# Sums of squares of x by four column groups of TensorE, and a weight ring of 19 slots beside 4 KB of descriptor space

### What does this kernel compute?

```python
def rms_norm(x, g):
    xf = x.astype(jnp.float32)
    y = xf * lax.rsqrt(jnp.mean(xf * xf, axis=-1, keepdims=True) + EPS)
    return (y * g.astype(jnp.float32)).astype(x.dtype)

# D_MODEL = 2048, SEQ = 512, D_FF = 5632
h = rms_norm(x, norm1_g[l])
proj = h @ w_in[l]
# ... three attentions on slices of proj, o is 2048 wide
x = x + o @ w_out[l]
h = rms_norm(x, norm2_g[l])
g, u = jnp.split(h @ w_up[l], 2, axis=-1)
g = causal_dwconv(g, conv_w[l], conv_b[l])
x = x + (jax.nn.gelu(g, approximate=False) * u) @ w_down[l]
```

### Which lines change?

1. POOL adds no squares any more. `x_sq` becomes a ring of 8 slices. A new step ("sumsq", part) in PE's order, after quarter 1 of tile 1, quarter 0 of tile 3, quarter 3 of tile 6 and quarter 0 of tile 10, multiplies four slices by a 128x32 matrix of 1/32 (`share`), slice g into the PSUM rows 32g to 32g+31, four column groups; the four parts accumulate. Each part waits for its four squares.
2. The step "ss" moves from 12.25 to 11. In it ACT first copies the bank to `ss_rows` in SBUF (a new 128x512 copy, behind the rounding of tile 15), then PE makes the same four matmuls with the column of ones. "rstd1q" moves from 13.75 to 12.75.
3. The program is built with 4096 bytes per partition for the descriptors of POOL's DMAs. Before, the argument was left at its default of 16384. The 12288 bytes are three tiles more: the ring has 19 slots, 20 at the start, 49 in all.

```diff
+SQ_RING = 8
+COL_GROUPS = 4
...
-    put(12.25, ("ss",))
-    put(13.75, ("rstd1q",))
+    for part, at in enumerate((1.25, 3, 6.75, 10)):
+        put(at, ("sumsq", part))
+    put(11, ("ss",))
+    put(12.75, ("rstd1q",))
...
+    share = tensor("share", [P // COL_GROUPS], F32, place(P // COL_GROUPS * 4))
...
-    x_sq = tensor("x_sq", [2, TT, 2, P], F32, keys_at)
-    x_sum = tensor("x_sum", [TT, 2, P], F32, keys_at + 8192)
+    x_sq = tensor("x_sq", [SQ_RING, TT, P], F32, keys_at)
+    ss_rows = tensor("ss_rows", [SEQ], F32, keys_at + 18432)
...
-            if kind == "xsplit" and step[1] % 2 and step[1] > 1:
-
-                j = step[1] // 2
-                pool.wait_ge(x_squared, 2 * j + 2)
-                first = x_sq[:, 0] if j == 1 else x_sum[:]
-                if j > 1:
-                    pool.wait_ge(x_summed, j - 1)
-                nc.gpsimd.tensor_tensor(x_sum[:], first, x_sq[:, j % 2], ALU.add).then_inc(x_summed, 1)
...
-                if j >= 2:
-
-                    act.wait_ge(x_summed, max(j - 2, 1))
-                nc.scalar.activation(x_sq[:, j % 2, :, k % 2, :], x_raw[:, :, k, :], ACT.Square).then_inc(x_squared, 1)
+                if k >= SQ_RING:
+
+                    act.wait_ge(sq_summed, (k - SQ_RING) // COL_GROUPS + 1)
+                nc.scalar.activation(x_sq[:, k % SQ_RING], x_raw[:, :, k, :], ACT.Square).then_inc(x_squared, 1)
...
+            elif kind == "ss":
+                act.wait_ge(sq_summed, KT // COL_GROUPS)
+                copy(ss_rows[:], bank[uses[("ss",)][0][0]][:], ss_rows_ready)
...
+            elif kind == "sumsq":
+                part = step[1]
+                pe.wait_ge(x_squared, COL_GROUPS * (part + 1))
+                acc = bank[uses[("ss",)][0][0]]
+                for g in range(COL_GROUPS):
+                    rows = slice(P // COL_GROUPS * g, P // COL_GROUPS * (g + 1))
+                    ins = nc.tensor.matmul(acc[rows, :], share[:], x_sq[:, (COL_GROUPS * part + g) % SQ_RING].rearrange("p t r -> p (t r)"),
+                                           start=part == 0, stop=part == KT // COL_GROUPS - 1)
+                ins.then_inc(sq_summed, 1)
...
-    nc = bacc.Bacc("TRN2", target_bir_lowering=False, num_devices=CORES)
+    nc = bacc.Bacc("TRN2", target_bir_lowering=False, num_devices=CORES, dynamic_dma_scratch_size=4096)
```

More of the change, by code:

```diff
@@ L269, in trunk_kernel @@
     uses = shared_uses(steps)
+    assert uses[("ss",)][0][1] is None
     nth, seen = {}, {}
@@ L1234, in _ @@
                 continue
-            if step in uses and not with_consts:
+            if (step in uses or kind == "sumsq") and not with_consts:
                 pe.wait_ge(consts, 1)
@@ L1248, in _ @@
                                      start=True, stop=True).then_inc(shared_full, 1)
+            elif kind == "sumsq":
[7 more added lines that the diff above has]
+                ins.then_inc(sq_summed, 1)
             elif kind == "ss":
-                pe.wait_ge(x_summed, PAIRS)
+                pe.wait_ge(ss_rows_ready, 1)
                 for t in range(TT):
-                    ins = nc.tensor.matmul(bank[shared][:, t:t + 1], x_sum[:, t, 0, :], ones[:], start=True, stop=True)
+                    ins = nc.tensor.matmul(bank[shared][:, t:t + 1], ss_rows[:, t * P:(t + 1) * P], ones[:], start=True, stop=True)
                 ins.then_inc(shared_full, 1)
```

14 lines of the change are left out of this document (6 added, 8 removed).

### Where does the old version spend its time?

How to read it: one execution, slowest core, us unless ns; L and a number is a source line. 1 busy time by engine, 2 the same in 40 slices (tenths; PEclk the granted TensorE clock), 3 DMA queues, 4 the chain that set the end, 5 groups by cost and what they waited for, 6 DMA issues and landing times.

```text
span 696.1 us, 7021 instructions; the slowest of 8 cores (688.5 to 696.1 us)
## 1 busy us (share of the span) xinstructions
PE 639.7 (92%) x2628; PEld 323.4 (46%) x2628; DVE 247.9 (36%) x437; ACT 219.8 (32%) x380; POOL 85.5 (12%) x78
## 2 busy tenths in 40 slices
PE   4989999999999989999999999999999986777676
PEld 3778877777657567663333333333333321111111
DVE  4985458974396787870111001100111000000000
ACT  5855344344655877751111101111011100000000
POOL 3481000041164540000000000000000000000000
PEclk9998999999999998999999999999999999999999
DMA  7999434555658899999999999999999999999996
GB/s 215 303 312 334 141 129 135 182 159 179 178 192 255 254 300 338 310 338 337 318 342 318 329 342 319 339 330 325 341 316 338 341 313 334 329 333 342 319 338 206
DMA packets 60635, 198.49 MB, mean 285 GB/s; under 512 B 6918, under 2 KB 13846, under 8 KB 60536
## 3 DMA queue, kind: packets, MB, share of 16 engines
q1 hardware_dynamic: 60042, 196.47, 86.0%
q0 software_dynamic: 560, 1.58, 1.3%
HBM read 197.46 MB, written 0.57 MB: 284 GB/s over the span
## 4 chain that ended last, share of the span: by engine, by line
PE 67%; DMA 23%; POOL 3%; DVE 2%; issue 2%; SPq 2%; ACT 2%; POOLq 0%; ACTq 0%
PE bank L1203 22%; DMA w_raw<-in_w_down 19%; PE bank L1139 11%; PE bank L1124 9%; PE bank L1126 9%; PE bank L1125 9%; POOL x_sum L644 2%; DMA x_raw<-in_xT 2%; DMA bias<-bias_dram 2%; PE bank L1330 1%; PE bank L1356 1%; PE bank L1226 1%; SPq L563 1%; PE bank L1312 1%; DVE w_lo L929 1%
## 5 line engine op out<-in xcount | busy, mean ns | idle before, releaser
L1203 PE MATMUL bank<-w_raw,x2T 128*66 128x512 f32 x352 | 155.4, 594 | 0.0
L929 DVE TENSOR_TENSOR w_lo<-w_raw,w_hi 128x1024 fp32r<-128x1024 f32 (+1 forms) x104 | 126.7, 1232 | 46.1 <-ACT w_hi L718 45.6
L1139 PE MATMUL bank<-w_raw,gated 128*64 128x512 f32 x352 | 93.4, 617 | 34.9 <-DMA w_raw<-in_w_down 33.6
L1124 PE MATMUL bank<-w_hi,acts_hi 128*128 128x512 f32 (+2 forms) x304 | 120.4, 396 | 4.8 <-DVE w_lo L929 4.6
L718 ACT ACTIVATE w_hi<-w_raw 128x1024 fp32r<-128x1024 f32 (+1 forms) x104 | 105.9, 1031 | 53.0 <-PE bank L1126 52.0
L1126 PE MATMUL bank<-w_hi,acts_lo 128*128 128x512 f32 (+2 forms) x304 | 116.9, 385 | 0.0
L1125 PE MATMUL bank<-w_lo,acts_hi 128*128 128x512 f32 (+2 forms) x304 | 116.7, 384 | 0.0
L1203 PEld LDWEIGHTS bank<-w_raw,x2T 128*66 128x66 f32 x352 | 47.3, 138 | 97.4 <-issue 97.2
L1139 PE MATMUL bank<-w_raw,x2T 128*64 128x512 f32 x352 | 80.4, 598 | 0.0
L1095 DVE SCALAR_TENSOR_TENSOR conv<-bank,conv_par,conv 128x64 f32<-128x64 f32 x88 | 18.9, 278 | 160.8 <-ACT conv L878 160.4
L1139 PEld LDWEIGHTS bank<-w_raw,gated 128*64 128x64 f32 x352 | 19.1, 135 | 108.0 <-DMA w_raw<-in_w_down 78.0
(11 more groups left out here) (169 smaller groups left out, 460.7 us busy)
## 6 DMA issues: line engine op xcount, KB each, us to landing
w_raw<-in_w_up SPq DMA_DIRECT2D x176, 512.0 KB, 18.9
w_raw<-in_w_down SPq DMA_DIRECT2D x87, 512.0 KB, 18.9
w_raw<-in_w_in SPq DMA_DIRECT2D x64, 512.0 KB, 7.5
w_raw<-in_w_out SPq DMA_DIRECT2D x32, 512.0 KB, 9.5
x_raw<-in_xT SPq DMA_DIRECT2D x7, 512.0 KB, 12.2
w_raw<-in_w_ckv SPq DMA_DIRECT2D x8, 328.0 KB, 12.4
resid<-in_xq POOLq DMA_DIRECT2D x1, 528.0 KB, 10.1
x_raw<-in_xT SPq DMA_DIRECT2D x2, 256.0 KB, 5.1
```

The costliest lines, as they stand in the source:

```text
L929: v.tensor_tensor(w_lo[slot][:, :, 0:m], w_raw[slot][:, :, 0:m], wide(w_hi[:, i % HI_RING, :, 0:m]), ALU.subtract).then_inc(lo_ready, 1)
L1124: nc.tensor.matmul(o, l_hi, r_hi, start=start, stop=False)
L1139: ins = nc.tensor.matmul(bank[b][OWN * k:OWN * (k + 1), :], lhs(k), w_raw[slot_of[i]][:, k, :], start=first, stop=last)
L1203: ins = nc.tensor.matmul(bank[b][0:ROWS, :], x2T[:, 2 * j + part, :], w_raw[slot_of[i]][:, part, :], start=j == 0 and part == 0, stop=j == ...
```

### How long did it take before?

| what | value |
|---|---|
| time, two runs | 696.11 and 710.88 us, median 703.5 |
| the profiled execution | 697.93 us, span of its slowest core 696.1 us |
| spans of the 8 cores | 688.5 to 696.1 us |
| PE, ACT, DVE, POOL busy | 92%, 32%, 36%, 12% |
| moved by DMA | 198.49 MB, mean 285 GB/s |

### What was expected?

PE and slot-limited loads were taken to set the pace first, w_down's loads the end: 697.93 - 4.7 (slots) - 1.9 (PE) = 691.3 us. Forecast band 688.5 to 694.5 us at 0.60; full range 685 to 701.5 us.

### Did it help?

New time over old: 0.9882, so faster.

| | before | after |
|---|---|---|
| time, median | 697.74 us | 688.92 us |
| ratio after / before, same chip | | 0.9882 (0.9867 to 0.9896) |
| profiled execution: time, span of the slowest core | 697.93, 696.1 us | 687.82, 686.0 us |
| spans of the 8 cores | 688.5 to 696.1 us | 679.4 to 686.0 us |
| PE, ACT, DVE, POOL busy | 92%, 32%, 36%, 12% | 93%, 32%, 34%, 9% |

The change is worth 1.2%, some 8.3 us of 700. That is within 2%, as forecast, and a little more than the 0.95% forecast (691.3 of 697.93 us). Three of the eight executions of the kernel before (710.88, 711.46 and 741.25 us) and one of the nine of the changed one (738.16 us) are slower than the rest, and the ratio is that of the others.

A forecast was written before the change was run, and what follows sets the result against it.

The forecast's parts named there:

- The two regimes and the slots: Loads wait for free slots first, then the queue stays full; three more slots save 4.7 us at the end.
- A sumsq at 1.05 us: On PE, four column groups run side by side, eight records in two rounds, so each sumsq costs 1.05 us.
- Rival A: The four groups don't run side by side: 694.7 us as pairs, 701.5 us if each matmul stands alone; chance 0.13.
- DVE freed from POOL, the front sooner by 1.7 us: Without POOL's additions PE's waits ahead of tiles 1 and 3 shrink; first quarter of tile 3 done at 22.6, not 24.3 us.
- The new wait at sumsq 1: In tile 3 PE waits some 2.1 us for the square of slice 7, from 22.6 to 24.75 us.
- rival C: PE gains more, by slice 6 landing sooner or no wait at sumsq 1, and a shorter "ss" wait: 688.2 us; chance 0.15.
- "ss": In tile 11 PE waits 1.1 us for ACT's copy, then four small matmuls take 0.9 us: 2.0 us added.
- The clock: From 52 to 60 us PE's clock is at 1.00, no longer half speed, which had lost 2.4 us.
- Rival D: The new 2.1 us wait lowers the clock in tiles 3 to 5, up to 2.4 us: 693.7; within the forecast's 0.60.
- The balance at the front: On PE 7.5 us go and 5.6 us are added, so it is 1.9 us sooner from tile 13 on.
- Rival E: Descriptor space is short, so a bias load that PE's attention waits for doubles: 700.2 us; chance 0.05 with the rest.
- rival B: The slots give nothing and only PE's 1.9 us are left: 696.0 us; chance 0.07.

The follow-up runs named there:

- the fourth kernel of the first section: The changed kernel with every buffer 12288 bytes higher, which leaves 16 ring slots, descriptor space still 4096 bytes: 698.72 us, 0.9955 of the kernel before.

### Why was the prediction right, and where it missed?

**The two regimes and the slots.** Right in kind: the end is set by w_down's loads, the rate in w_up is the same 331 GB/s, and slots alone move the end. The size was given as 4.7 us and "can't be more". The slots alone measured 6.1 us (5.0 to 7.1), 5.6 us by another pair, 1.4 to 1.6 us each in the kernel with 14. So 1.58 us a slot is a fair price, but the word "can't" was too strong for three of them. The lead in bytes at 312 us is 3.0 tiles, 4.7 us, as said, and the five-slot step measures less and not more a slot, so the excess is likely scatter. PE's waits for w_down were to fall by 4.7 us in all. From the end of w_up to the last tile PE has 35.0 us of gaps before and 32.6 after (mean of the 8 cores), and the stretch is shorter by 4.2 us: the stretch moved by nearly what was said, the recorded gaps by half of it. Why the gaps give only half is not shown.

**A sumsq at 1.05 us.** Right: 1.06 and 1.07 us, two rounds of four that start together. The rows with two groups did carry over to four. The Trainium skill (TensorE: Matmul & The Clock Gate, "The mechanism") has matmuls start and end in program order. By the prediction's strict reading of it a sumsq was to be 1.9 us. That figure was itself too low, as its five rounds of 0.43 us and the entries make 2.4 us for four groups as for two. The trace has 1.06 us. It does not tell which record belongs to which matmul, so it speaks against that reading and not against the rule. The estimate from the ratio for three groups (the same page of the Trainium skill, "Measured speedup vs the span model") was 1.3 us, also above the trace. Rival A fell, and the kernel with one group shows its far end: 3.62 us a sumsq, and the whole gain gone.

**DVE freed from POOL, the front sooner by 1.7 us.** Right in mechanism: with the additions put back, DVE's steps are slow again and PE is at sumsq 1 later by 1.1 us. The prediction had PE there at 22.6 us, and it was there at 22.4 us on core 0 and at 22.6 us on the mean. Right too that most of this is lost again behind it. What the prediction did not see is that POOL's lateness at "ss" comes in good part from the same contention: 5 of the 13.21 us of the earlier trace rows are one addition held up while DVE ran.

**The new wait at sumsq 1: the term that missed most.** It was to be 2.1 us, and is 0.77 us on core 0 and 0.73 us on the mean. The step read: slice 6 starts on ACT at 22.31 us, "the change doesn't move it". That was the landing of one load on one core in one execution. On core 5 of the same execution before, ACT's timeline has:

```profile
20.96 0.72 ACT L718 ACTIVATE acts_hi<-x_raw,par 128x512 fp32r<-128x512 f32 x1 [0.16 <-DMA x_raw<-in_xT]
```

1.35 us sooner than on core 0, which was the latest of the eight (20.81 to 22.31 us). After, it is 20.32 to 21.74 us. In the fourth kernel of the first section it lies between 20.66 and 23.50 us, and there PE waits 2.70 us on core 0. So the wait exists as described, its size goes by the core and the execution, and the prediction took a late landing as fixed. It is half of rival C, which I gave 0.15. A smaller miss stands beside it: sumsq 2 was to find its squares ready, with PE there at 35 us. PE was there at 33.5 us and waited 0.21 us, on three other cores 0.3 to 0.5 us, and 1.79 us on core 0 when the changed kernel ran again.

**"ss".** A wait of 1.1 us was said and 0.80 us measured; the four small matmuls take 0.92 us, to 48.66 us, where 0.9 was said. Right.

**The clock.** Right: 1.00 from 52 to 60 us, and 1.00 on all eight cores from 20 to 28 us, around the new wait. Rival D fell. What half clock costs was seen again where POOL kept the sums.

**The balance at the front.** 1.9 us was said, 2.4 us measured on the mean of the cores, 3.7 us on core 0 (63.4 against 59.8 us). Tile 16 was to start near 61 us and starts at 59.35 us. Of the 1.8 us by which core 0 is better than said, the shorter waits at sumsq 1 and "ss" give 1.3 and 0.3. The sum was made for core 0, where the clock was lowest before (granted 0.59 from 52 to 60 us, 0.62 to 0.80 on the other seven), so less was there to be won on the others. Over kernels and chips the gain at tile 15 is 1.2 to 2.4 us, around the forecast of 1.9.

**Descriptor space.** Right at nothing. Rival E fell, and so did rival B.

**What was not in the sum at all.** The pace of the products. Tiles 16 to 66 without 51 and 53, whose length varies from core to core in every kernel, take 162.7 or 162.8 us in each of the five kernels with a pace of 5.55 us and 160.7 or 160.8 us in all those with 5.44 or 5.45: 2.0 us. With it the sum is 4.7 + 2.0 + 1.2 to 2.4, so 7.9 to 9.1 us, and the ratio says 8.3 us (7.3 to 9.3). The forecast had 6.6 us; the term that it lacked is the pace, and it is small enough to stay within the range. The two profiled executions, one each, are 10.1 us apart, with the 1.6 us at tiles 75 and 76 among them.

### What carries over to other kernels?

Where two engines share a path into SBUF, the price of work on one of them is paid by the other: taking GpSimd's additions away (its busy share fell from 12% to 9%) helped twice, as TensorE no longer waits for GpSimd and VectorE's `acts_lo` steps in front of it take about half the time. It paid only because four narrow matmuls ran side by side (1.06 against 3.62 us). In a program that ends with its loads, space given back to the prefetch ring is worth the bytes of a tile over the rate, about 1.6 us a slot here; three slots gave more (6.1 us) than the sums on TensorE (2.0 and 3.2 us). A row of a merged timeline can hide one long instruction among short ones: ask for each alone. And before a wait for a load enters a sum, read that load on the other cores too: its landing moved by 1.5 us within one execution.
